# Expert token rows by an indirect transfer and transposes in place of one-hot matmuls

## The diff under test

ScalarE signals when HTOK is complete. GpSimd then stores HTOK to a DRAM tensor of 512 rows of 4 KB. For the first pair the rows are still gathered by one-hot matmuls. From the second pair on, the token number of each of the 128 rows is computed by four small matmuls (one-hot times a column of token numbers), VectorE turns it into an integer index, and GpSimd issues an indirect transfer of 128 rows of 4 KB from DRAM into XG, which lies in the place of HTOK's first tile. TensorE turns them by eight transposes, which stand in the middle of the scatter of the pair before. The one-hot matrix of the next pair is made earlier, right behind the gated one. Before the first pair TensorE now waits for the eviction of both halves of the first gather, not only of the first.

```diff
+            def expert_rows(layer):
+                pool.wait_ge(tokens_copied, layer + 1)
+                if layer:
+                    pool.wait_ge(rows_gathered, 16 * (MOE_PAIRS - 1) * layer)
+                for t in range(TT):
+                    pool.dma_start(TOKEN_ROWS[t * P:t * P + P, :], HTOK[:, t, :]).then_inc(tokens_stored, 16)
+                pool.wait_ge(tokens_stored, 16 * TT * (layer + 1))
+                pool.wait_ge(first_gathered, layer + 1)
+                for pair in range(1, MOE_PAIRS):
+                    pool.wait_ge(index_ready, (MOE_PAIRS - 1) * layer + pair)
+                    pool.indirect_dma_start(XG, None, TOKEN_ROWS,
+                                            bass.IndirectOffsetOnAxis(ap=INDEX[:, :], axis=0))\
+                        .then_inc(rows_gathered, 16)
...
@@ TensorE
                 pe.wait_ge(big_free[halves[0][0]], halves[0][1])
+                pe.wait_ge(big_free[halves[1][0]], halves[1][1]).then_inc(first_gathered, 1)
...
-                            if which == 0 and q == 2:
-                                pe.wait_ge(big_free[halves[1][0]], halves[1][1])
...
+                    if not last_pair:
+                        pe.wait_ge(onehot_ready, me.next("onehot_ready"))
+                        for t in range(TT):
+                            ins = pe.matmul(PT[:, N:N + 1], ONEH[:, t, :, :].rearrange("p a b -> p (a b)"),
+                                            vec("token", t), start=t == 0, stop=t == TT - 1)
                     ins.then_inc(pt_filled, 1)
...
-                    if not last_pair:
-                        k_next = me.next_big()
-                        pe.wait_ge(onehot_ready, me.next("onehot_ready"))
-                        pe.wait_ge(big_free[k_next % 2], me.over(k_next - 2))
-                        gather(k_next, range(4))
...
-                    if not last_pair:
-                        gather(k_next, range(4, KT)).then_inc(big_filled, 1)
...
                     for m2 in range(4):
+                        if m2 == 2 and not last_pair:
+                            k_next = me.next_big()
+                            pe.wait_ge(rows_gathered, me.next("rows_gathered", 16))
+                            pe.wait_ge(big_free[k_next % 2], me.over(k_next - 2))
+                            for k in range(KT):
+                                last = pe.transpose(BIG[k_next % 2][:, k * P:k * P + P], XG[:, of_tile(k)],
+                                                    const("ident"))
+                            last.then_inc(big_filled, 1)
...
@@ VectorE
                     dve.tensor_tensor(GONEH, ONEH, gate, ALU.mult).then_inc(gates_ready, 1)
+                    if following is not None:
+                        dve.wait_ge(gates_ready, me.next("gates_ready"))
+                        onehots(following)
                     m_pt = me.next_pt()
                     dve.wait_ge(pt_filled, me.pt_fills(m_pt))
+                    if following is not None:
+                        dve.tensor_copy(INDEX[:, :], PT[:, N:N + 1]).then_inc(index_ready, 1)
                     dve.tensor_copy(GSCAT, PT[:, 0:N]).then_inc(pt_free, 1)
-                    if following is not None:
-                        onehots(following)
```

More of the change, by code:

```diff
@@ L48 @@
            ("filt_bias", 8), ("cf_b1", 16), ("cf_dw_w", (2 * TAPS + 1) * 8), ("cf_dw_b", 8),
-           ("cf_ln_g", 8), ("cf_ln_b", 8), ("cf_b2", 8), ("iota", CAP)]
+           ("cf_ln_g", 8), ("cf_ln_b", 8), ("cf_b2", 8), ("iota", CAP), ("token", TT)]
 NV = sum(n for _, n in VECTORS)
@@ L497, in build @@
         STAT = sb("STAT", [P, 12])
+        INDEX = ctx.enter_context(nc.sbuf_tensor("INDEX", [P, 1], mybir.dt.uint32))
+        TOKEN_ROWS = nc.dram_tensor("token_rows", (N, D), F, kind="Internal").ap()
         SPILL = ctx.enter_context(nc.sbuf_tensor("SPILL", [P, D], mybir.dt.bfloat16))
@@ L624, in build @@
         HTOK = at(TT, D)
+        XG = HTOK[:, 0, :]
         XS = at(KT, P)
@@ L762, in build @@
         cf_weights = sem("cf_weights")
+        tokens_copied = sem("tokens_copied")
+        tokens_stored = sem("tokens_stored")
+        first_gathered = sem("first_gathered")
+        index_ready = sem("index_ready")
+        rows_gathered = sem("rows_gathered")
         cf_filled = sem("cf_filled")
@@ L1109, in _ @@
             pool.dma_start(FSMALL, A["filt_small"]).then_inc(hyena_loaded, 16)
+            def expert_rows(layer):
[11 more added lines that the diff above has]
+                        .then_inc(rows_gathered, 16)
+            expert_rows(0)
             for j in range(1, KT):
@@ L1125, in _ @@
                 pool.tensor_tensor(CF_ADDED[:, 2], CF_ADDED[:, 1], a12, ALU.add).then_inc(cf_weights, 1)
+            expert_rows(1)
         @block.tensor
@@ L1858, in of_tile @@
                     return slice(first, first + 2 * P - 1, 2)
[L1860 to L1866, removed]
                 pe.wait_ge(onehot_ready, me.next("onehot_ready"))
@@ L1988, in experts @@
                 with pe.Fori(0, turns) as i:
-                    me.enter(i, dict(PER_TURN, onehot_ready=2, gates_ready=2, y_half_copied=2))
+                    me.enter(i, dict(PER_TURN, onehot_ready=2, gates_ready=2, y_half_copied=2, rows_gathered=32))
                     expert_pair(0, False)
@@ L2403, in experts @@
                         act.preload_act_table(ACT.Silu)
+                act.wait_ge(big_free[(k_use - 1) % 2], me.over(k_use - 1))
+                act.wait_ge(big_free[k_use % 2], me.over(k_use)).then_inc(tokens_copied, 1)
                 me.pt += 4
@@ L2427, in expert_pair @@
                     act.activation(HXT.rearrange("p a b -> p (a b)"), PT[:, :], ACT.Copy).then_inc(pt_free, 1)
-                    if not last_pair:
-                        gathered()
                     k_use = me.next_big()
@@ L2434, in expert_pair @@
                     act.activation(YK[:, 512:1024], BIG[k_use % 2][:, 512:1024], ACT.Copy).then_inc(big_free[k_use % 2], 1)
-                    me.big += 4
+                    me.big += 2
+                    if not last_pair:
+                        gathered()
+                    me.big += 2
                 with act.Fori(0, MOE_PAIRS - 1) as i:
@@ L3102, in experts @@
                 me.big += 2
+                dve.wait_ge(big_filled, me.fills(me.big - 1))
                 def expert_pair(these, following):
@@ L3116, in expert_pair @@
                     dve.tensor_tensor(HX, SIL, BIG[k_use % 2][:, :], ALU.mult).then_inc(big_free[k_use % 2], 1)
-                    if following is not None:
-                        me.big += 1
                     me.pt += 1
@@ L3121, in expert_pair @@
                     for m2 in range(4):
+                        if m2 == 2 and following is not None:
+                            me.big += 1
                         k_use = me.next_big()
@@ L3130, in experts @@
                 with dve.Fori(0, MOE_PAIRS - 1) as i:
-                    me.enter(i, dict(PER_PAIR, onehot_ready=1))
+                    me.enter(i, dict(PER_PAIR, onehot_ready=1, gates_ready=1))
                     expert_pair(bass.ds(i * 2, 2), bass.ds(i * 2 + 2, 2))
@@ L3134, in experts @@
                 expert_pair(slice(N_EXPERTS - 2, N_EXPERTS), None)
+                me.next("gates_ready")
             dve.memset(ROUTER[:, DEPTH * KT * N_EXPERTS:], 0.0)
@@ L3256, in lay_out @@
         "cf_b2": cols(x["cf_b2_2"]),
+        "token": (np.arange(TT) * P + np.arange(P)[:, None]).astype(f32),
         "iota": np.broadcast_to(np.arange(1, CAP + 1, dtype=f32)[None, :], (P, CAP)),
```

## The program it belongs to

```python
def _ec_moe(h, router, w1, w3, w2):
    cap = EC_CAPACITY * n // N_EXPERTS            # 2 * 512 // 16 = 64
    probs = softmax(einsum('bnd,de->ben', h, router), axis=1)
    gates, idx = lax.top_k(probs, cap)
    xs = h[bidx, idx]                             # the gathered rows
    a = einsum('becd,edf->becf', xs, w1)
    g = einsum('becd,edf->becf', xs, w3)
    y = einsum('becf,efd->becd', silu(a) * g, w2) * gates[..., None]
    return zeros_like(h).at[bidx, idx].add(y)
```

## Baseline

| what | value |
|---|---|
| median of 3 runs | 2940.08 us (2937.72 to 2941.35) |
| the profiled execution | 2936.34 us, span 2934.5 us |
| TensorE (PE) busy | 2816.4 us, 96% |
| VectorE (DVE), ScalarE (ACT), GpSimd (POOL) busy | 46%, 26%, 8% |
| the chain that ended last | PE 84%, DVE 10%, ACT 3%, issue 2%, DMA 1% |
| transfers | 586.59 MB, mean 200 GB/s; 419 to 423 GB/s in slices 26 to 30 and 35 to 38 of 40 |

### One profiled run, no edit

One profiled execution on the slowest core, in us unless ns is written; L12 is line 12 of the kernel. 1 busy time (PEld: TensorE's weight loads), 2 busy tenths in 40 slices (PEclk: granted clock), 3 DMA queues, 4 the chain that ended last, 5 costly groups with the idle time before them and its releaser, 6 DMA issues.

```text
span 2934.5 us, 33844 instructions
## 1 busy us (share of the span) xinstructions
PE 2816.4 (96%) x13312; PEld 1524.1 (52%) x13312; DVE 1359.1 (46%) x2569; ACT 770.3 (26%) x1410; POOL 224.6 (8%) x253
## 2 busy tenths in 40 slices
PE   7999999999999999999999989999999999999998
PEld 3565555655556555576444644444445735444442
DVE  2687675885355664774585741112115813121112
ACT  4333554440222452433251120000003231000001
POOL 2323112100011000000000000000002300000000
PEclk9999999999999999999999999999999999999999
DMA  7335111232244321232210158999993217999996
GB/s 315 103 114 187 61 63 51 65 144 72 85 150 172 123 81 49 82 120 77 72 58 15 66 207 367 421 422 421 421 420 144 103 67 303 410 421 421 421 421 283
DMA packets 90672, 586.59 MB, mean 200 GB/s; under 512 B 10192, under 2 KB 10192, under 8 KB 29232
## 3 DMA queue, kind: packets, MB, share of 16 engines
q1 hardware_dynamic: 69696, 502.56, 42.7%
q0 software_dynamic: 20848, 82.26, 8.3%
HBM read 582.68 MB, written 2.10 MB: 199 GB/s over the span
## 4 chain that ended last, share of the span: by engine, by line
PE 84%; DVE 10%; ACT 3%; issue 2%; DMA 1%; POOL 0%; DVEq 0%; SPq 0%; ACTq 0%; POOLq 0%
PE BIG L1136 43%; PE PJ L1136 20%; PE BIG L1980 4%; PE PT L1465 4%; PE PT L1481 4%; PE BIG L1448 2%; DVE SPILL L2501 2%; PE BIG L1452 2%; PE PT L1136 1%; DVE ARENA L3023 1%; PE PJ L1185 1%; ACT ARENA L2184 1%; DVE STAT L2762 1%; PE BIG L1441 1%; PE PT L1956 1%
## 5 line engine op out<-in xcount | busy, mean ns | idle before, releaser
L1136 PE MATMUL BIG<-ARENA 128*64 128x512 f32 (+3 forms) x2720 | 565.7, 458 | 6.5 <-DVE ARENA L3097 2.5
L1136 PEld LDWEIGHTS BIG<-ARENA 128*64 128x64 f32 (+1 forms) x2720 | 302.5, 169 | 255.4 <-issue 224.3
L1136 PE MATMUL PJ<-HT,W 128*128 128x512 f32 (+2 forms) x1040 | 396.7, 530 | 7.4 <-DVE ARENA L2733 2.6
L1136 PE MATMUL BIG<-W,ARENA 128*64 128x512 f32 (+1 forms) x1280 | 282.0, 573 | 0.9 <-DVE ARENA L2945 0.9
L1136 PEld LDWEIGHTS PJ<-HT,W 128*128 128x128 f32 x1040 | 192.2, 191 | 164.3 <-issue 125.1
L3126 DVE SCALAR_TENSOR_TENSOR XC<-BIG,MOD,XC 128x512 f32<-128x512 f32 x128 | 90.2, 747 | 379.6 <-PE BIG L1980 379.6
L2195 ACT ACTIVATE ARENA<-PT 128x512 f32<-128x512 f32 (+1 forms) x264 | 145.4, 583 | 425.4 <-PE PT L1465 424.7
L1136 PE MATMUL BIG<-HT,W 128*128 128x512 f32 (+1 forms) x600 | 235.9, 552 | 2.4 <-DVE ARENA L2899 2.1
L1136 PEld LDWEIGHTS BIG<-W,ARENA 128*64 128x64 f32 (+1 forms) x1280 | 107.4, 142 | 160.9 <-issue 154.8
L2762 DVE TENSOR_REDUCE STAT<-BIG 128x1 f32<-128x512 f32 (+5 forms) x240 | 169.8, 724 | 40.7 <-PE BIG L1452 35.7
L1136 PE MATMUL BIG<-HT,ARENA 128*64 128x512 f32 (+1 forms) x632 | 182.9, 573 | 0.0
(11 more groups left out here) (325 smaller groups left out, 2997.9 us busy)
## 6 DMA issues: line engine op xcount, KB each, us to landing
ARENA<-in_exp_w SPq DMA_DIRECT2D x168, 1024.0 KB, 18.4
W<-in_exp_w SPq DMA_DIRECT2D x144, 1024.0 KB, 17.0
W<-in_units SPq DMA_DIRECT2D x89, 1024.0 KB, 4.9
HT<-in_exp_w SPq DMA_DIRECT2D x72, 1024.0 KB, 22.2
W<-in_mod_rows POOLq DMA_DIRECT2D x67, 512.0 KB, 3.9
ARENA<-in_mod_rows POOLq DMA_DIRECT2D x61, 512.0 KB, 4.1
ARENA<-in_bias_b POOLq DMA_DIRECT2D x16, 384.0 KB, 5.4
XC<-in_x SPq DMA_DIRECT2D x1, 3072.0 KB, 10.1
```

The lines of the kernel that those rows point to most:

```text
L1136: ins = pe.matmul(out, lhsT, rhs, start=start, stop=stop, skip_group_check=skip)
```

## A guess before measuring

The prediction took transfers to bound the expert loops. Per layer 9.8 + 1 + 0.8 - 3.3 = 8.3 us, for both layers 16.6 us slower, gave 2956 us, range 2941 to 2970.

## On the chip

Run time stayed within half a per cent, up by 0.31%.

The change makes the kernel slower: 2948.21 us (median of 6 runs, 2947.21 to 2952.08) against 2938.74 us in the same runs, a ratio of 1.0031 with a 95% interval of 1.0021 to 1.0041, or 9.5 us. The profiled execution took 2947.61 us, span 2945.5 us.

A forecast was written before the change was run, and what follows sets the result against it.

The forecast's parts named there:

- the direction: Whole kernel: the change makes it slower, by 16.6 us over both layers; chance of slower 0.75.
- the sum: Per layer: 9.8 us for gathered rows, 1 for the copy, 0.8 for the loop's later start, less 3.3: 8.3 us slower.
- Transfers bound the expert loops: Both expert loops: weight transfers decide the end; 184.5 MB per layer at 421 GB/s take 438 us.
- TensorE saves 6.5 us per pair, 91 us in all: Expert loops: two gathers leave TensorE, eight transposes return; about 6.5 us saved, seven pairs, two layers, 91 us.
- almost none of it can be kept: Expert loops: weights come no sooner, so TensorE waits for them; only 3.3 us per layer of its saving is won.
- the gathered rows cost 8.7 to 10.9 us per layer: Each layer's loop: seven reads of 512 KB, 3.67 MB, through full engines; 9.8 us taken.
- the later start: Before each layer's loop: it starts later behind the eviction of the first gather's second half, 0.8 us.
- the rate at 421 GB/s: Loop transfers: the rate measured in the middle of layer 0's loop, used for the weights' 438 us.
- 3.3 us at the end of the layer: End of each layer: TensorE ran about 3.3 us behind the transfers, and this much can be won.
- the copy falls largely into the stretch before the loop: Before the loop: the 2.1 MB copy runs largely where the engines are 0.29 busy; 1 us left for it.
- The way to the other side: Loops: engines only mirror TensorE's pace and can exceed 421 GB/s; all 91 us come home, about 2849 us; faster 0.12.

## Afterwards

### Why the direction was right and the sum was not

The main cause: after the change the stream of expert weights sets both expert loops, and the change adds to that stream. With all else left in place and only the indirect transfers of the gathered rows left out, the kernel took 2931.8 us instead of 2948.2 us. With every weight load cut to half its bytes, so that transfers had room, it took 2922.2 us, 17 us less than the kernel before with the same cut loads. With whole loads it is 9.5 us slower.

- "Transfers bound the expert loops": right for the kernel after, too strong for the kernel before. There both limits lay side by side. TensorE never waited for a weight (2.5 us idle in a loop of 454 us), and with half the weight bytes the loop was still 454 us, so TensorE set it; a ring of 16 units hid that the transfers, 59.8 us for a pair's 25.17 MB at 421 GB/s, were slightly slower than TensorE's 58.05 us. After the change the engines are still 1.01 busy, and TensorE waits 9.2 us in layer 0's loop and 9.6 us in layer 1's for weights. When a run moved the transposes so that 11.5 us of TensorE's waits for VectorE went away, its waits for weights grew by 11.8 us and the loop kept its length (458.2 against 456.9 us in layer 0, 456.5 against 457.0 in layer 1).

- That TensorE saves 6.5 us per pair, 91 us in all, and that almost none of it can be kept: the conclusion held, the size did not. With room for the transfers the change shortens a loop by only 10.5 us (454.0 to 443.4 us), some 21 us in both. The gather matmuls took 7 x (3.87 + 3.86) = 54.1 us of a loop, from the start of each half to the start of what follows it. Back come the transposes (8.2 us) and the small matmuls for the index (6.7 us), which the sum left out. (By lengths, 4.04 + 3.93 - 1.12 is 6.85 us a pair; the prediction's 6.5 us is near the count from start to start.) More comes back as idle time, because the gather's two halves had covered the waits for VectorE's hidden rows and for ScalarE's copy of their transposes: these and the waits in the scatter grew from 2.5 to 24.9 us per loop. Before, the two waits (1.3 and 1.2 us) stood in the last pair alone, the one without a gather. Matmuls that stayed became longer too: the 576 whose weights lie in the tile W went from 594 to 610 ns (606 with room for the transfers), while the granted clock of the loop went from a mean of 1.00 to 0.98 of 2.4 GHz, with or without that room, and idle gaps of 1.2 to 1.5 us (up to 2.9 us without the room) stood in every pair. That the gaps lowered the clock is not shown by a run of its own.

- That the gathered rows cost 8.7 to 10.9 us per layer, taken as 9.8: nearly right. Leaving out the fetch gave 7.9 us per layer.

- What failed is the size of the sum: 8.3 us per layer (9.8 for the gathered rows, 1 for the copy, 0.8 for the later start, less 3.3), where 4.0 and 5.1 us were measured. First, it kept the rate at 421 GB/s. After the change it was 426 GB/s, and also where the rows were not fetched: the 184.5 MB of weights that a layer loads in its loop take 438.2 us at the one rate and 433.1 us at the other, 5.1 us less per layer. Second, it gave back 3.3 us at the end of the layer, as if TensorE would end up closer behind the last weights. In layer 1 the last transfer ended at 2906.3 us before and 2916.6 us after, and the last scatter began 6.0 and 6.8 us later: nothing was won. The last pair fetches no rows and waits for no weight there; it runs at TensorE's pace behind a wait in the pair before. Third, the kernel before had left the engines idle for some 1.2 us (layer 0, 1800 to 1820 us) until the second pair freed places, and the kernel after has no such gap. In all, for layer 0, with the 0.8 us taken over from layer 1: 8.6 us of rows (3.67 MB at 426 GB/s), less 5.1, less 1.2, plus 0.8 are 3.1 us, against a loop that grew by 2.9 us. The misses pull against each other: nothing won at the end makes a layer 4.1 us longer than the sum had it, the rate and the missing gap make it 6.3 us shorter. That they partly cancel is luck.

- That the copy falls largely into the stretch before the loop and costs 1 us, and the later start 0.8 us: the later start was 1.1 and 2.1 us; the new wait for the second half's eviction alone is 1.3 and 1.2 us, and the first gather itself was 0.2 us shorter in layer 0 and 0.8 us longer in layer 1. In the 10 us that begin 8.35 us before layer 1's loop the transfers' share was 0.66, where it had been 0.29, and no wait on the copy shows.

- The way to the other side, that the engines could give far more than 421 GB/s and all 91 us would come home, failed on both halves: the engines gave 426 GB/s, and there were not 91 us to bring home. The Trainium skill (DMA: Bandwidth & Descriptors, Specifications) puts the ceiling of the fabric into SBUF at 435 GB/s; no full 10 us of the loops here lie above 432 GB/s, and 426 GB/s with a share of 1.01 agrees with being close to it.

What stays open is why the rate rose from 421 to 426 GB/s. It isn't the fetched rows, for it was there without them. Nor does it look as if gather matmuls and transfers disturbed each other while both run: averaged over six pairs of layer 0 the kernel before moved 420.8 GB/s around its gathers and 421.0 to 421.7 GB/s in the other stages of a pair.

### What to carry to other kernels

Where an engine and the transfers are both nearly full, taking work off the engine pays only down to the time of the transfers, and a replacement that itself goes through them makes the stage longer. Matmuls that stand between two hand-offs to other engines are worth less than their own time, for the waits that they cover come out when they go; price a removal by the hand-offs beside it. To see which of two limits binds, give one of them room in both kernels (here half the weight bytes) and compare the loops.

### What the runs showed of the hardware

A load to 64 of 128 partitions moved half the bytes in the same time: 207 GB/s at a share of 1.02, against 421 GB/s for whole loads, where a load of half of each of 128 partitions' bytes left a third of the engines' time free (share 0.63). The Trainium skill (SBUF — State Buffer, Door 1: The DMA port swizzle) says that partitions 0 to 63 reach only half of the ports, with 196 GB/s measured and about 218 GB/s as the limit; the 207 GB/s of this case lie between the two.

An indirect transfer of 128 rows of 4 KB landed 8.6 us after its issue (median of 14) beside a queue of weights whose units of 1024 KB took 19.9 to 24.5 us (medians), and it cost the weights about what its bytes cost at the full rate (7.9 us per layer measured, 8.6 us by bytes).
